# A two-layer hybrid MoE backbone: shared expert in buffers of its own, its products and the router's between the norms, norms in two operations

**Profile.** How to read it: one execution, slowest core, us unless ns; L and a number is a source line. 1 busy time by engine, 2 the same in 40 slices (tenths; PEclk the granted TensorE clock), 3 DMA queues, 4 the chain that set the end, 5 groups by cost and what they waited for, 6 DMA issues and landing times.

```text
span 2365.5 us, 34534 instructions
## 1 busy us (share of the span) xinstructions
PE 1993.6 (84%) x14259; PEld 1109.3 (47%) x14260; DVE 880.3 (37%) x1878; ACT 398.5 (17%) x797; POOL 256.1 (11%) x240
## 2 busy tenths in 40 slices
PE   2986968877689999999996749877859999999894
PEld 2464763666554443434342327664644444444342
DVE  1463652427432222222221555353462333333234
ACT  0331322320011111111110013323211111111010
POOL 1120220011111111111111102120110000000000
PEclk9998998999699999999998879888979999999997
DMA  9214141782259999999993812101229999898960
GB/s 261 82 57 147 64 141 54 233 270 105 91 205 420 414 399 370 416 388 398 364 391 146 339 43 72 57 31 53 97 104 395 420 359 411 352 384 334 417 253 33
DMA packets 165876, 565.97 MB, mean 239 GB/s; under 512 B 18568, under 2 KB 101256, under 8 KB 114776
## 3 DMA queue, kind: packets, MB, share of 16 engines
q1 hardware_dynamic: 141488, 497.92, 54.1%
q0 software_dynamic: 18848, 64.20, 7.2%
q10 hardware_dynamic: 5384, 1.64, 0.4%
HBM read 551.00 MB, written 27.36 MB: 245 GB/s over the span
## 4 chain that ended last, share of the span: by engine, by line
PE 69%; DVE 15%; DMA 5%; issue 5%; ACT 3%; POOL 2%; SPq 0%; DVEq 0%; ACTq 0%; POOLq 0%
PE bank L760 66%; DVE U L1615 7%; ACT U L1380 3%; DMA ring<-in_w_mod 2%; POOL rout L596 2%; PE bank L1188 1%; DMA U<-in_moe_w 1%; DVE X L1615 1%; DVE U L2103 1%; PE bank L1032 1%; DMA ring<-in_w_out 1%; DVE U L1765 1%; DVE stats L1624 1%; DVE stats L1625 1%; DMA ring<-in_moe_w 1%
## 5 line engine op out<-in xcount | busy, mean ns | idle before, releaser
L760 PE MATMUL bank<-U 128*128 128x128 bf16 (+9 forms) x5144 | 939.5, 397 | 66.7 <-ACT U L1380 22.6
L760 PEld LDWEIGHTS bank<-U 128*128 128x128 bf16 (+6 forms) x5144 | 424.6, 130 | 383.4 <-issue 292.9
L1380 ACT ACTIVATE U<-bank 128x512 f32<-128x512 f32 (+6 forms) x508 | 244.6, 497 | 1506.4 <-PE bank L760 1305.7
L760 PE MATMUL bank<-ring,U 128*32 128x512 f32 (+3 forms) x1680 | 468.5, 556 | 31.1 <-ACT U L1380 12.2
L760 PE MATMUL bank<-EW,U 128*32 128x512 f32 (+2 forms) x984 | 313.9, 601 | 9.1 <-ACT U L1380 6.5
L760 PEld LDWEIGHTS bank<-ring,U 128*32 128x32 f32 (+2 forms) x1680 | 186.6, 144 | 183.3 <-issue 145.5
L2103 DVE SCALAR_TENSOR_TENSOR U<-bank,idxf,U 128x256 f32<-128x256 f32 x76 | 36.8, 484 | 515.4 <-ACT U L1380 515.4
L760 PE MATMUL bank<-hT,U 128*32 128x512 f32 (+2 forms) x592 | 209.1, 602 | 2.7 <-DVE U L2192 2.7
L1615 DVE TENSOR_TENSOR U<-U,bank 128x512 f32<-128x512 f32 (+1 forms) x224 | 129.0, 579 | 203.0 <-PE bank L760 125.7
L1615 DVE TENSOR_TENSOR U<-U 128x512 f32<-128x512 f32 (+6 forms) x207 | 184.8, 941 | 18.3 <-DMA U<-y_dram 16.9
L760 PE MATMUL bank<-ring,hT 128*128 128x256 f32 (+1 forms) x864 | 183.7, 375 | 0.0
(11 more groups left out here) (199 smaller groups left out, 1273.6 us busy)
## 6 DMA issues: line engine op xcount, KB each, us to landing
U<-in_moe_w SPq DMA_DIRECT2D x150, 1024.0 KB, 15.6
ring<-in_moe_w SPq DMA_DIRECT2D x104, 1024.0 KB, 14.3
EW<-in_moe_w SPq DMA_DIRECT2D x78, 1024.0 KB, 14.1
hT<-in_moe_w SPq DMA_DIRECT2D x52, 1024.0 KB, 13.2
ring<-in_w_mod SPq DMA_DIRECT2D x48, 1024.0 KB, 5.7
ring<-in_w_in SPq DMA_DIRECT2D x22, 1024.0 KB, 6.6
ring<-in_w_out SPq DMA_DIRECT2D x8, 1024.0 KB, 5.4
U<-y_dram POOLq DMA_DIRECT2D x4, 2048.0 KB, 10.0
```

Source lines behind the costliest of these rows:

```text
L760: return nc.tensor.matmul(o, lhsT, rhs, start=start, stop=stop)
L1380: return nc.scalar.activation(o, i, f, **kw)
```

**Old kernel.**

| what | before |
|---|---|
| time, median of 2 runs (range) | 2367.47 us (2364.38 to 2370.56) |
| the profiled execution's own time | 2367.31 us |
| its span in the trace | 2365.5 us |
| TensorE matmul busy | 1993.6 us, 84% |
| VectorE busy | 880.3 us, 37% |
| ScalarE, GpSimd busy | 398.5 us, 256.1 us |
| mean granted TensorE clock | 0.935 |
| DRAM traffic | 245 GB/s over the span |

**Computes.**

```python
x = layer_norm(DEEPNORM_ALPHA * x + g_a * mx, ln1_w[l], ln1_b[l])     # mx = mixed heads @ w_out
hx = modulate(x, sh_f, sc_f)                                          # normalize, * (1 + scale) + shift
...
scores = jax.nn.sigmoid(jnp.dot(h, router_w))                         # 64 experts, top 8 by scores + bias
top_w = ROUTED_SCALE * top_s / jnp.sum(top_s, axis=-1, keepdims=True)
hid = jax.nn.silu(xb @ w1[e]) * (xb @ w3[e])                          # per expert, 1024 -> 256
out = (hid @ w2[e]) * wts[:, None]                                    # 256 -> 1024
shared = (jax.nn.silu(h @ sw1) * (h @ sw3)) @ sw2                     # one shared expert, same sizes
ff = routed + shared
x = layer_norm(DEEPNORM_ALPHA * x + g_f * ff, ln2_w[l], ln2_b[l])
```

**Patch.** The slots of `CAPS` are set anew: one middle rank per layer gets none and goes to the loop, and the last rank gets one; 176 and 112 slots are left. The shared expert's weights leave the ring of four buffers and get buffers of their own, loaded once attention is done; the waits of the expert loads follow. A norm with its scale and shift becomes two operations of VectorE, and the power takes only the columns that are used. The normed rows have one buffer in layer 0. TensorE turns each tile, computes its logits and the first up-products of the shared expert between the projections and turns of the other tiles. ScalarE takes both halves of the shared expert's output. At the end of layer 0 GpSimd adds two of the eight read-back rows and the shared output. The core of the diff:

```diff
...
-CAPS = ((4, 4, 9, 8, 6, 6) + (5,) * 4 + (4,) * 8 + (3,) * 13 + (2,) * 20 + (1,) * 12 + (0,),
-        (4, 8, 6) + (4,) * 3 + (3,) * 9 + (2,) * 11 + (1,) * 37 + (0,))
+CAPS = ((4, 4, 9, 8, 6, 6) + (5,) * 4 + (4,) * 7 + (0,) + (3,) * 12 + (2,) * 21 + (1,) * 13,
+        (4, 8, 6) + (4, 4, 0) + (3,) * 9 + (2,) * 10 + (1,) * 39)
...
          + [("cq", 0), ("ckv", 0), ("uq", 0), ("ukv", 0)]
-         + [("out", u) for u in range(4)] + [("sw1", 0), ("sw3", 0), ("sw2", 0)])
+         + [("out", u) for u in range(4)])
...
-        H = u(a0 + 8192, 2, 1024)
-        GT = u(a0 + 10240, 2, UC)
+        HROW = [[u(12288, 1024)] * 4, [u(12288, 1024), u(5120, 1024)]]
+        GT = u(13312, 512)
...
+        SHG = u(9216, 256)
+        HID = u(11264, 2, 256)
+        HIDT = u(11776, 256)
+        SW13 = U[:, 13824:17920].rearrange("p (m c n) -> p m c n", m=2, c=KC)
+        SW2 = U[:, 17920:19968].rearrange("p (c n) -> p c n", c=2)
...
                         cols(n, A["w_out"][l], k * UC, UC, "(c p) n -> p c n")
-                    elif name in ("sw1", "sw3"):
-                        cols(n, A["shared_w1" if name == "sw1" else "shared_w3"][l], 0, UC)
-                    else:
-                        load_unit(n, unit(n).rearrange("p (c n) -> p c n", c=2),
-                                  A["shared_w2"][l].rearrange("(p c) n -> p c n", c=2))
+
+                sp.wait_ge(sem("attn_out"), item0[l] + len(items[l]))
+                for m, name in enumerate(("shared_w1", "shared_w3")):
+                    sp.dma_start(SW13[:, m, :, :], A[name][l].rearrange("(p c) n -> p c n", c=KC)).then_inc(sem("sw_landed"), 16)
+                sp.dma_start(SW2, A["shared_w2"][l].rearrange("(p c) n -> p c n", c=2)).then_inc(sem("sw_landed"), 16)
...
-                    elif n == 1:
-                        sp.wait_ge(sem("attn_out"), item0[l] + len(items[l]))
                     elif n == 2:
                         sp.wait_ge(sem("unit_done"), unit_no(l, *UNITS[-1]) + 1)
+                    elif n == 3:
+                        sp.wait_ge(sem("shared_up_done"), TILES * l + len(tiles_of(l)))
                     elif n == 4:
-                        sp.wait_ge(sem("h_turned"), TILES * l + len(tiles_of(l)))
-                        if l == 0:
-                            for x in range(2):
-                                sp.wait_ge(sem(f"h_stored{x}"), 16 * TILES // 2)
-                        else:
-                            sp.wait_ge(sem("piece_ready"), 6)
+                        sp.wait_ge(sem("shared_down_done"), TILES * l + len(tiles_of(l)))
                     if n == EARLY[l]:
                         sp.wait_ge(sem("table_ready"), l + 1)
...
-                gp.tensor_tensor(rout[:, :], rin[:, :], half[:, :], ALU.pow).then_inc(sem("rstd_ready"), 1)
+                cols = rstd_cols(l, name)
+                gp.tensor_tensor(rout[:, cols], rin[:, cols], half[:, cols], ALU.pow).then_inc(sem("rstd_ready"), 1)
...
+                gp.wait_ge(sem("sff_ready"), 2 * TILES)
                 for n, t in enumerate(tiles):
+                    pair = RB[n % 2][1][:, 2, :]
+                    gp.wait_ge(sem(f"rb_landed{n % 2}1"), 16 * (n // 2 + 1))
+                    gp.tensor_tensor(pair, pair, RB[n % 2][1][:, 3, :], ALU.add).then_inc(sem("rb_added"), 1)
+                    gp.wait_ge(sem("rb_added"), 2 * n + 1)
+                    gp.tensor_tensor(pair, pair, FF[:, n, :], ALU.add).then_inc(sem("rb_added"), 1)
                     if n + 2 < len(tiles):
                         read_back(n + 2)
...
-                            pe.wait_ge(sem("mix_added"), 4 * TILES * l + q - 3)
+                        if x >= 2 and k % 2 == 0:
+                            pe.wait_ge(sem("mix_added"), 2 * TILES * l + 2 * (x - 2) + k // 2 + 1)
                         for c in range(KC):
-                            last = mm(bank[4 + k][:, 0:UC], mixT[:, c, t * P:(t + 1) * P], unit(n)[:, c * UC:(c + 1) * UC], c == 0, c == KC - 1)
+                            last = mm(bank[4 + 2 * (x % 2) + k // 2][:, (k % 2) * UC:(k % 2 + 1) * UC], mixT[:, c, t * P:(t + 1) * P],
+                                      unit(n)[:, c * UC:(c + 1) * UC], c == 0, c == KC - 1)
                         part_done(last, l, "out", k, x)
...
+                def logits(x):
+
+                    t = tiles[x]
+                    pe.wait_ge(sem("ht2_low"), TILES * l + x + 1)
+                    pe.wait_ge(sem("ht2_high"), TILES * l + x + 1)
                     for c in range(KC):
-                        last = mm(bank[7][:, x * NE:(x + 1) * NE], hT[:, c, t * P:(t + 1) * P], rw[:, l, c, :], c == 0, c == KC - 1)
-                last.then_inc(sem("logits_done"), 1)
+                        last = mm(bank[3][:, 256 + x * NE:256 + (x + 1) * NE], hT[:, c, t * P:(t + 1) * P], rw[:, l, c, :], c == 0, c == KC - 1)
+                    if x == nt - 1:
+                        last.then_inc(sem("logits_done"), 1)
...
+                    for m in range(2):
                         for c in range(KC):
-                            last = mm(bank[2 + x % 2][:, m * EH:(m + 1) * EH], hT[:, c, t * P:(t + 1) * P], unit(n)[:, c * UC:(c + 1) * UC], c == 0, c == KC - 1)
-                        if name == "sw3":
-                            part_done(last, l, name, 0, x)
-                        elif x == nt - 1:
-                            part_done(last, l, name, 0, 0)
-
-                def shared_up_next(x):
-
-                    pe.wait_ge(sem("shid_ready"), TILES * l + x - 1)
-                    shared_up(x)
+                            last = mm(bank[2 + 2 * (x % 2)][:, m * EH:(m + 1) * EH], hT[:, c, t * P:(t + 1) * P], SW13[:, m, c, :], c == 0, c == KC - 1)
+                    last.then_inc(sem("shared_up_done"), 1)
...
+                project(0)
+                project(1)
+                turn_h(0)
+                if nt == 4:
+                    project(2)
+                    turn_h(1)
+                    project(3)
+                logits(0)
                 shared_up(0)
+                if nt == 4:
+                    turn_h(2)
+                    logits(1)
+                    shared_up(1)
+                    turn_h(3)
+                    logits(2)
+                    logits(3)
+                else:
+                    turn_h(1)
+                    logits(1)
+                pe.wait_ge(sem("mix_added"), 2 * TILES * l + 2 * nt)
+                shared_down(0)
...
                 last.then_inc(sem("places_done"), 1)
+                if nt == 4:
+                    shared_down(1)
 
...
-                shared_up(1)
+                if nt == 4:
+                    shared_up(2)
...
-                shared_down(0)
+                shared_up(nt - 1)
...
-                shared_up_next(2)
-                shared_down(1)
+                slots(0)
+                shared_down(2)
                 extra_table()
-                slots(0)
-                shared_up_next(3)
-                shared_down(2)
                 slots(1)
                 shared_down(3)
                 slots(2)
...
+                def shared_out(x):
+                    act.wait_ge(sem("shid_turned"), TILES * l + x + 1)
+                    do(HIDT, bank[3][:, 0:EH], ACT.Copy).then_inc(sem("shidt_ready"), 1)
+                    act.wait_ge(sem("shared_down_done"), TILES * l + x + 1)
+                    for y in range(2):
+                        do(FF[:, x, y * 512:(y + 1) * 512], bank[5 + y][:, :], ACT.Copy).then_inc(sem("sff_ready"), 1)
...
+                    shared_sig(2)
+                    shared_sig(3)
+                    shared_out(2)
+                    shared_out(3)
+                else:
+                    turned_table()
                     piece(0)
-                shared_sig(0)
-
-                act.wait_ge(sem("pc_turned"), l + 1)
...
+            def norm_rows(l, name, t, o, w, b, at=lambda a: a, of=lambda a: a):
+
                 stats_of(t)
-                inverse(l, name, t, mv[:, t, 1:2], rin[:, 0:1], 1.0)
-                src = by_chunk(X[:, t, :]) if name == "post2" else X[:, t, :]
-                then(V_.tensor_scalar(o, src, mv[:, t, 0:1], rout[:, 0:1], ALU.subtract, ALU.mult))
+                V_.tensor_scalar(rin[:, 0:1], mv[:, t, 1:2], 1.0, EPS, ALU.mult, ALU.add).then_inc(sem("var_ready"), 1)
+                V_.scalar_tensor_tensor(at(o), of(X[:, t, :]), mv[:, t, 0:1], of(w), ALU.subtract, ALU.mult).then_inc(sem("centred"), 1)
+                dve.wait_ge(sem("centred"), norm_no(l, name, t))
+                dve.wait_ge(sem("rstd_ready"), rstd_no(l, name, t))
+                return V_.scalar_tensor_tensor(at(o), at(o), rout[:, 0:1], of(b), ALU.mult, ALU.add)
...
+                    for y in range(2):
+                        wait_part(dve, l, "out", 2 * y, x)
+                        wait_part(dve, l, "out", 2 * y + 1, x)
+                        cols = slice(512 * y, 512 * y + 512)
+                        if y:
```

(178 more changed lines are left out.)

53 lines of the change are left out of this document (22 added, 31 removed).

**Forecast.** TensorE's order and VectorE's norms bound attention to experts; TensorE's per-step chain and weight loads run nearly level in the loops. Savings 25 + 11 + 20 + 14 + 8 + 7 = 85 us, 2367 - 85 = 2282 us, range 2245 to 2325.

**Outcome.** Run time went down by 1.5%.

The changed kernel takes 2332.85 us (median of 2 runs, 2330.41 to 2335.28) against 2367.47 us: a ratio of 0.9852, 95% interval 0.9823 to 0.988.

What follows compares the result with a forecast made beforehand.

Steps and rivals of the forecast that it cites:

- A step less per loop: Expert loops: new caps make 44 and 28 steps of 45 and 29, saving 11 and 14 us.
- Start of layer 0's experts: Layer 0 before its expert loop: shorter norms, logits about 17 us earlier, first up-product off the path; 25 us saved.
- Start of layer 1's experts: Layer 1 before its expert loop: norms, half the logits and one up-product off the path; 20 us saved.
- opposite case: Both loops: loads bind, shared weights delay the norms' rows, only about 30 us kept; 2337 us, chance 0.17 for within 2%.
- Half the logits and one up-product off layer 1's path: Layer 1, start of the experts: these TensorE products leave the path, part of the 20 us with the norms.
- The early load wait of 12.75 us in layer 1 mostly gone: Layer 1: the 12.75 us wait for an expert's load mostly disappears, saving 8 us.
- Tails: Ends of both layers: two-operation norms and two sums moved to GpSimd save 7 us.

**Why the prediction was too good.**

The kernel got 1.5% faster, where 3.6% (2282 us) had been forecast. The two traces differ by 32.1 us, where the terms of the forecast add up to 85: the start of layer 0's experts, the steps that were taken out and the tails gave time back, and two stretches took 42 us of it away again. **The main single cause of the shortfall is a second turn of layer 0's overflow loop: 30.5 us between the two turns' gated products, and 32 us came back when one rank got its third slot again and nothing else was changed but the slots.** The start of layer 1's experts missed its term by as much, 12.0 us lost where 20 had been forecast as gained, from more than one cause.

- *A step less per loop, with the loop behind it as it was.* The first half held: 44 steps instead of 45 saved 12.8 us in layer 0 and 28 instead of 29 saved 18.5 us in layer 1, against 11 and 14 forecast (the 18.5 also hold what the early load wait gave). The second half failed, and it wasn't even stated as a term: the prediction counted the slots and took the overflow loop's one turn for given. But the new list also took a slot from a rank whose tokens needed it, and this expert went to the loop, at a whole turn of 30.5 us. A step costs 13.1 us, so the turn took more than the step had saved. With the slot taken from another rank instead, the loop made one turn and the step stayed saved.
- *Start of layer 0's experts, 25 us.* It gained 32.3. The mechanism was as told: per tile VectorE's chain fell from 19.5 to 13.6 us (from one tile's first product to the next's; 14.3 and 15.3 in the later tiles, where VectorE also waited for TensorE), TensorE then became the limit, and the logits stood 20.6 us earlier after attention, where 17 had been forecast; the other 11.7 us came behind them, where the first up-products no longer stand. It gained that much although VectorE waited 6.2 us longer for the rows (25.14 instead of 18.94).
- *Start of layer 1's experts, 20 us gained.* This step failed with the wrong sign: it took 12.0 us more. One cause is that the loads of the shared expert and, right behind them in their queue, of the first routed expert now start as attention ends, together with the rows that the first norm needs: VectorE waited 25.47 us for these instead of 11.66. With the loads made to wait for the rows, the wait was 11.55 us again, and both layers together gave back 16 us. The prediction had the delay only inside its opposite case. (The Trainium skill, "DMA: Bandwidth & Descriptors", section "Issuing engines are not separate DMA queues", says that transfers started by different engines run on the same 16 DMA engines and interleave. The trace agrees: rows issued by GpSimd took 18.5 us to land beside the sync engine's loads and 7.3 without them.)
- *Half the logits and one up-product off layer 1's path*, a part of the same 20 us. It failed: the products were written between the norms, but they need a VectorE copy that stood behind both norms of the second tile in VectorE's program, so TensorE idled for 12.30 us and did them afterwards. With that copy moved between the two norms, the last logits came 5.9 us sooner and the kernel was 9 us faster. With the loads made to wait as well, layer 1's start gained 10.3 us on the kernel before, half of the 20: these products then stood on the chain that ended last with 11.82 us of TensorE, ahead of the second tile's logits, and not off the path. Whether that is all of the missing 10 us isn't shown.
- *The early load wait of 12.75 us in layer 1 mostly gone, 8 us.* It went, but gave only about 4.4 us: the step that held it took 22.3 us before, and 17.9 after like those around it. Near the end of the loop the chain held two load waits before (15.34 and 11.86 us) and one after (13.97); by the gated products they stretched the loop by about 12 us before and 15 after, so nothing was gained there. The load of 13.97 us is issued just after the sync engine's queue was held by the load ahead of it, until TensorE's products ended. An earlier start didn't help it: with the slot put back, the loads behind the rows and the copy moved, layer 1's steps started 22 us sooner after attention, and it was 14.35 us.
- *Tails, 7 us.* They gave 9.9 and 5.3 us, twice as much.
- *The opposite case* put 2337 us if the loads bound both loops and the shared weights delayed the rows. It came close in time by luck: the rows were delayed, but the loads didn't bind the loops, apart from the late wait in layer 1's. Layer 0's steps kept their pace of 13.1 us without a load wait, and both loops kept the step that was taken out; the second turn, which this case didn't hold, stood in its place.

With the slot put back, the loads behind the rows and the copy moved, the kernel took 2277.93 us, a ratio of 0.9633: the three edits are nearly additive (52 us together, 57 as a sum of each alone). That this lies near the 2282 us of the forecast is partly luck: layer 0's start then gained 40.0 us where 25 had been forecast, and layer 1's 10.3 where it had been 20.

**What to carry to other kernels.**

Where a fixed plan has an overflow path, price a cut in the plan by what falls over: one unit too few for one expert cost a turn of 30.5 us here, where the step saved was worth 13.1, and a unit taken elsewhere cost nothing. When loads are moved earlier, list what else is in flight at the new time and whether someone waits for it; small transfers on the path go first. And to weave work between other work, check the order of the program on each engine that feeds it: one copy in the wrong place keeps the other engine idle all the same.

**What the runs showed of the hardware.**

The power on GpSimd takes 1.64 us for 8 columns, 1.01 for 4 and 0.70 for 2 while VectorE rests. In the new norm it has one column, but runs beside VectorE's first operation, and it took 1.46 to 1.53 us beside the contiguous form and 2.08 to 2.13 beside the strided one, ending 0.3 to 0.4 us after it. The operation's own time is hidden, then, but the power gains little from having one column. Timeline of the kernel after:

```profile
547.22 1.28 DVE L1722 SCALAR_TENSOR_TENSOR X<-X,mv,U 128x1024 f32<-128x1024 f32 x1
547.39 1.53 POOL L607 TENSOR_TENSOR rout<-rin,half 128x1 f32<-128x1 f32 x1 [24.63 <-DVE rin L1721]
...
551.99 1.95 DVE L1722 SCALAR_TENSOR_TENSOR U<-X,mv,U 128x1024 f32<-128x1024 f32 x1
552.15 2.09 POOL L607 TENSOR_TENSOR rout<-rin,half 128x1 f32<-128x1 f32 x1 [3.23 <-DVE rin L1721]
```

The other way round, VectorE's second operation of a norm took 3.31 us in the first tile of layer 0's tail, where GpSimd's new addition had begun 0.12 us ahead of it. It took 3.30 and 3.29 in the next two tiles, where an addition ran too, and 1.28 in the last one, where none did:

```profile
1323.65 2.34 POOL L765 TENSOR_TENSOR hT<-hT 128x1024 f32<-128x1024 f32 x1
1323.77 3.31 DVE L1725 SCALAR_TENSOR_TENSOR X<-X,rout,U 128x1024 f32<-128x1024 f32 x1 [0.53 <-POOL rout L607]
```

The Trainium skill, "SBUF — State Buffer", section "Who interferes with whom", says that a VectorE instruction with two inputs in SBUF contends with a GpSimd instruction that reads SBUF, and that the order of issue decides which of the two blocks. Both stretches agree with it: the one that began second ended after the first. No run here took the one beside the other away, so what it costs the norms in all wasn't measured.
